# The second layer's input transposed in two steps inside the queries' product, and attention heads and splits in another order

**Profiler page.** The page is one execution under the profiler, slowest core; times in us unless marked ns, Lnnn a source line. Parts: engine busy times, 40 slices in busy tenths (PEclk is TensorE's granted clock), DMA queues, the critical chain, the costliest instruction groups (busy, mean ns, idle before and its releaser), DMA issues.

```text
span 1319.3 us, 20846 instructions
## 1 busy us (share of the span) xinstructions
PE 908.7 (69%) x8853; PEld 612.7 (46%) x8853; DVE 351.8 (27%) x829; ACT 348.2 (26%) x756; POOL 13.6 (1%) x29
## 2 busy tenths in 40 slices
PE   7998986475655756466879868856655566465676
PEld 6886853242333423233679647533423334232345
DVE  5756431010111101011654464210101111010125
ACT  6654331010011001101745644200100111110026
POOL 1000000000000000000000000000000000000000
PEclk9989999797889878888989879988978889788899
DMA  9833699999999999999964136799999999999981
GB/s 352 298 127 131 257 361 417 421 422 422 421 419 418 419 425 420 421 421 387 345 229 155 73 128 252 303 422 422 421 419 419 421 422 418 423 422 421 422 333 48
DMA packets 82779, 457.65 MB, mean 347 GB/s; under 512 B 9320, under 2 KB 11904, under 8 KB 66304
## 3 DMA queue, kind: packets, MB, share of 16 engines
q1 hardware_dynamic: 79920, 453.37, 85.2%
q10 hardware_dynamic: 2768, 2.88, 0.8%
HBM read 455.19 MB, written 1.05 MB: 346 GB/s over the span
## 4 chain that ended last, share of the span: by engine, by line
PE 45%; DMA 39%; DVE 6%; SPq 4%; ACT 3%; issue 3%; DVEq 0%; ACTq 0%
DMA ring<-in_moe_w_up_dram 36%; PE pb L1572 11%; PE pb L1336 8%; PE pb L1318 7%; PE pb L1543 4%; PE pb L1590 4%; SPq L433 3%; PE acc L1355 3%; PE acc L1599 3%; DMA ring<-in_moe_w_down_dram 2%; DMA ring<-in_ple_w_gate_dram 1%; PE pb L1637 1%; PE pb L1499 1%; DVE hT_lo L928 1%; PE pb L1577 1%
## 5 line engine op out<-in xcount | busy, mean ns | idle before, releaser
L1572 PE MATMUL pb<-ring,work 128*32 128x256 f32 x3968 | 285.4, 450 | 243.1 <-DMA ring<-in_moe_w_up_dram 242.6
L1572 PEld LDWEIGHTS pb<-ring,work 128*32 128x32 f32 x3968 | 157.2, 129 | 365.5 <-issue 320.9
L1146 DVE TENSOR_TENSOR work<-work,pb 128x128 f32<-128x128 f32 x64 | 18.4, 288 | 504.8 <-ACT work L776 504.8
L776 ACT ACTIVATE work<-pb 128x128 f32<-128x128 f32 x64 | 17.8, 278 | 480.3 <-PE pb L1572 480.3
L1590 PE MATMUL pb<-ring,work 128*32 128x256 f32 x2048 | 123.8, 382 | 26.9 <-ACT work L778 26.9
L403 DVE TENSOR_TENSOR w_lo<-ring,w_hi 128x512 fp32r<-128x512 f32 x176 | 114.7, 690 | 66.7 <-ACT w_hi L394 66.5
L394 ACT ACTIVATE w_hi<-ring 128x512 fp32r<-128x512 f32 x176 | 104.7, 631 | 88.0 <-PE pb L1318 40.3
L1151 DVE COPY work<-pb 32x256 f32<-32x256 f32 x128 | 54.3, 424 | 180.2 <-PE pb L1590 179.4
L1590 PEld LDWEIGHTS pb<-ring,work 128*32 128x32 f32 x2048 | 63.0, 109 | 69.0 <-ACT work L778 26.8
L783 ACT ACTIVATE work<-pb 32x256 f32<-32x256 f32 x128 | 47.8, 373 | 136.2 <-PE pb L1590 134.6
L1543 PEld LDWEIGHTS pb<-work,hn 128*128 128x128 f32 x512 | 64.2, 205 | 20.4 <-issue 19.5
(11 more groups left out here) (229 smaller groups left out, 959.9 us busy)
## 6 DMA issues: line engine op xcount, KB each, us to landing
ring<-in_moe_w_down_dram SPq DMA_DIRECT2D x64, 2048.0 KB, 29.3
ring<-in_moe_w_gate_dram SPq DMA_DIRECT2D x62, 2048.0 KB, 30.9
ring<-in_moe_w_up_dram SPq DMA_DIRECT2D x62, 2048.0 KB, 30.4
ring<-in_a_w_in_dram SPq DMA_DIRECT2D x7, 2048.0 KB, 16.9
ring<-in_ple_w_gate_dram SPq DMA_DIRECT2D x4, 2048.0 KB, 17.0
ring<-in_w_kv_dram SPq DMA_DIRECT2D x4, 2048.0 KB, 25.7
ring<-in_a_w_o_dram SPq DMA_DIRECT2D x2, 2048.0 KB, 18.7
parked<-in_moe_w_gate_dram SPq DMA_DIRECT2D x2, 2048.0 KB, 12.8
```

The source lines that it names most:

```text
L1572: last = pe.matmul(pb[SLOTS * g:SLOTS * g + SLOTS, 2, 0:256], xg[:, c, at:at + SLOTS], both[:, :, cut:cut + P], start=c == 0, stop=c == NC ...
```

**Starting point.**

- median of 3 runs: 1317.19 us (1316.05 to 1317.41)
- profiled execution: its own time, its span: 1321.44 us, 1319.3 us
- PE busy / DVE busy / ACT busy: 69% / 27% / 26% of the span
- DMA in the six slices of 33 us from 660 to 858 us: 229, 155, 73, 128, 252, 303 GB/s
- DMA in the next twelve slices: 418 to 423 GB/s
- granted TensorE clock 661 to 671, 671 to 707.5, 707.5 to 730, 762 to 770, 770 to 792 us: 0.68, 0.95, 1.00, 0.82, 0.76

**Reference program.**

```python
def chunk_attention(h, w_q, rel_bias, k_pad, v_pad):
    q = (h @ w_q).reshape(B_, S_, B_HEADS, B_HEAD_DIM)
    ...
        s = jnp.einsum('bqhd,bkhd->bhqk', qc, kb).astype(jnp.float32) * ATTN_SCALE + bias
        s = jnp.where(valid, s, NEG_INF)
        w = jax.nn.softmax(s, axis=-1).astype(vb.dtype)
        return jnp.einsum('bhqk,bkhd->bqhd', w, vb)
...
    for i in range(DEPTH):
        if i == N_A_LAYERS:
            kv = rmsnorm(x, kv_norm) @ w_kv
            k_sh, v_sh = jnp.split(kv, 2, axis=-1)
            ...
        h = rmsnorm(x, norm_mix[i])
        if i < N_A_LAYERS:
            mix = hgrn2_mixer(h, lower_bounds[i], a_w_in[i], a_out_norm[i]) @ a_w_o[i]
        else:
            mix = chunk_attention(h, b_w_q[j], b_rel_bias[j], k_pad, v_pad) @ b_w_o[j]
        x = x + mix
        x = x + hier_moe(...)
        x = x + (p[i] @ ple_w_proj[i]) * jax.nn.sigmoid(rmsnorm(x, norm_ple[i]) @ ple_w_gate[i])
```

**Modification.**

`qT_hi` moves from `hn` to a free part of `work`, so the input stays readable. The transposes of stage 3 use banks 2 and 3 in turn: the first two groups (of four) before the queries' product, the third and fourth inside it, after its first and third pieces; ScalarE starts on each group as it is there, and VectorE waits once for both sets of a bank. `parts` no longer waits for two banks in this stage. In the attention, the turns of heads 6 and 7 and the values of head 4 are issued inside the product of values 1; six of the eight pieces of `("b", 8)` are split before `attended(1)`, the other two after head 8's turn, and the first half's output is split after heads 9 and 11.

```diff
@@ -129,7 +129,6 @@
         xs = sb("xs", [P, NT, D])
         hn_at = -(-nc.sbuf_base // 32) * 32
         hn = sb("hn", [P, NT, NC, P])
-        qT_hi = nc.alloc_sbuf_tensor_at("qT_hi", [P, NC, SEQ], F32R, offset=hn_at)
         qT_lo = nc.alloc_sbuf_tensor_at("qT_lo", [P, NC, SEQ], F32R, offset=xs_at)
         parked_at = -(-nc.sbuf_base // 32) * 32
         hT_hi = sb("hT_hi", [P, NC, SEQ], F32R)
@@ -169,6 +168,7 @@
         o_lo = nc.alloc_sbuf_tensor_at("o_lo", [P, HALF_A, SEQ], F32R, offset=work_at)
         mixed_t = ((o_hi, o_lo), (hT_hi[:, HALF_A:], hT_lo[:, HALF_A:]),
                    (hT_hi[:, :HALF_A], hT_lo[:, :HALF_A]), (hT_hi[:, HALF_A:], hT_lo[:, HALF_A:]))
+        qT_hi = nc.alloc_sbuf_tensor_at("qT_hi", [P, NC, SEQ], F32R, offset=work_at + 4 * 4096)
         bench = ring[:, BENCH_SLOT]
 
 
@@ -597,13 +597,12 @@
             def turned_high(stage):
 
                 for b in range(4):
-                    act.wait_ge(tr_ps, 4 * stage + (4 if stage == 3 else b + 1))
+                    bank = 2 + b % 2 if stage == 3 else b
+                    act.wait_ge(tr_ps, 4 * stage + b + 1)
                     for n in STAGE_SETS[stage]:
                         gain, x_hi, _ = sets[n]
-                        if n == 3:
-                            act.wait_ge(ht_ready, split_at(2, 2 * b + 1))
                         for u in range(2):
-                            act.activation(x_hi[:, 2 * b + u], pb[:, b, SEQ * u:SEQ * u + SEQ], ACT.Copy,
+                            act.activation(x_hi[:, 2 * b + u], pb[:, bank, SEQ * u:SEQ * u + SEQ], ACT.Copy,
                                            scale=gains[:, gain, 2 * b + u:2 * b + u + 1]).then_inc(hT_hi_ready, 1)
 
             def plain(n):
@@ -921,11 +920,12 @@
             def turned_low(stage):
 
                 for b in range(4):
+                    bank = 2 + b % 2 if stage == 3 else b
+                    dve.wait_ge(hT_hi_ready, split_at(STAGE_SETS[stage][-1], 2 * b + 1))
                     for n in STAGE_SETS[stage]:
                         gain, x_hi, x_lo = sets[n]
-                        dve.wait_ge(hT_hi_ready, split_at(n, 2 * b + 1))
                         for c in (2 * b, 2 * b + 1):
-                            dve.scalar_tensor_tensor(out=x_lo[:, c], in0=pb[:, b, SEQ * (c % 2):SEQ * (c % 2) + SEQ],
+                            dve.scalar_tensor_tensor(out=x_lo[:, c], in0=pb[:, bank, SEQ * (c % 2):SEQ * (c % 2) + SEQ],
                                                      scalar=gains[:, gain, c:c + 1], in1=x_hi[:, c].bitcast(F32),
                                                      op0=ALU.mult, op1=ALU.subtract).then_inc(ht_ready, 1)
 
@@ -1225,6 +1225,15 @@
                     step.link(dve.tensor_copy(hi, bank))
                     dve.tensor_tensor(lo, bank, hi.bitcast(F32), ALU.subtract).then_inc(ot_ready, 1)
 
+            def split_first_half(a):
+                if a == 0:
+                    dve.wait_ge(qkv_ps, 12)
+                    dve.wait_ge(oa_ready, 2)
+                c = slice(a, a + 2)
+                step.link(dve.tensor_copy(hT_hi[:, c], oT[:, c]))
+                dve.tensor_tensor(hT_lo[:, c], oT[:, c], hT_hi[:, c].bitcast(F32),
+                                  ALU.subtract).then_inc(ot_ready, 1)
+
             dve.wait_ge(late_in, 32)
             dve.wait_ge(bias_mask, 1)
             for h in range(2):
@@ -1239,17 +1248,15 @@
                     if first < n < end - 1:
                         reciprocals(n + 1)
                     turned(n)
+                    if n == HALF_B:
+                        low(dve, ("b", 8), (6, 7))
+                    if n in (HALF_B + 1, HALF_B + 3):
+                        split_first_half(n - HALF_B - 1)
                     if n == first + 4:
                         attended(2 * h)
+                if h == 0:
+                    low(dve, ("b", 8), range(6))
                 attended(2 * h + 1)
-                if h == 0:
-                    low(dve, ("b", 8))
-                    dve.wait_ge(qkv_ps, 12)
-                    dve.wait_ge(oa_ready, 2)
-                    for c in (slice(0, 2), slice(2, 4)):
-                        step.link(dve.tensor_copy(hT_hi[:, c], oT[:, c]))
-                        dve.tensor_tensor(hT_lo[:, c], oT[:, c], hT_hi[:, c].bitcast(F32),
-                                          ALU.subtract).then_inc(ot_ready, 1)
             low(dve, ("b", 9))
             moe(1)
             embed(1)
@@ -1292,6 +1299,18 @@
                             last = pe.transpose(pb[:, b, at:at + P], hn[:, t, c], ident[:])
                     last.then_inc(tr_ps, 1)
 
+            def transposes_in_turns(b):
+
+                if b == 0:
+                    pe.wait_ge(hn_ready, 2 * 3 + 2)
+                elif b >= 2:
+                    pe.wait_ge(ht_ready, split_at(3, 2 * b - 3))
+                for c in (2 * b, 2 * b + 1):
+                    for t in range(NT):
+                        at = SEQ * (c % 2) + P * t
+                        last = pe.transpose(pb[:, 2 + b % 2, at:at + P], hn[:, t, c], ident[:])
+                last.then_inc(tr_ps, 1)
+
             def split_weight(key, u):
 
                 k = PIECES * dense.index(key) + u
@@ -1301,12 +1320,15 @@
 
             def parts(key, c, n):
 
-                pe.wait_ge(ht_ready, max(split_at(n, c), split_at(max(STAGE_SETS[SET_STAGE[n]]), 3)))
+                if SET_STAGE[n] == 3:
+                    pe.wait_ge(ht_ready, split_at(n, c))
+                else:
+                    pe.wait_ge(ht_ready, max(split_at(n, c), split_at(n, 3)))
                 hi, lo = split_weight(key, c)
                 x_hi, x_lo = sets[n][1:]
                 return ((hi, x_hi), (hi, x_lo), (lo, x_hi))
 
-            def by_feature(key, n, banks, free):
+            def by_feature(key, n, banks, free, behind=None):
 
                 for b in range(2):
                     free(b)
@@ -1323,6 +1345,8 @@
                             yield last
                     if c < NC - 1:
                         last.then_inc(piece_used, 1)
+                    if behind:
+                        behind(c)
                 yield last
 
             def by_token(key, n, banks, free, behind=None):
@@ -1612,14 +1636,16 @@
             embed(0)
 
             inject(first=1).then_inc(injected, 1)
-            transposes_by_feature(3)
-
-            def project_qkv(n, free):
+            transposes_in_turns(0)
+            transposes_in_turns(1)
+
+            def project_qkv(n, free, behind=None):
                 kind, first = QKV[n][1], QKV_BANKS[n]
                 project = by_token if kind == 2 else by_feature
+                more = (behind,) if behind else ()
                 if n == 1:
                     pe.wait_ge(ht_ready, split_at(3, NC - 1))
-                for last in project(("b", 2 + n), 2 if kind == 0 else 3, (first, first + 1), free):
+                for last in project(("b", 2 + n), 2 if kind == 0 else 3, (first, first + 1), free, *more):
                     last.then_inc(qkv_ps, 1)
 
             def after_evac(count):
@@ -1670,20 +1696,36 @@
                 if n % 4 == 2:
                     last.then_inc(oa_ps, 1)
 
-            def heads(h, before_last=None):
+            def last_values(n):
+
+                def turns(c):
+                    if c == 1:
+                        turn_probs(n)
+                    elif c == 2:
+                        p_v(n - 2)
+                    elif c == 4:
+                        turn_probs(n + 1)
+
+                pe.wait_ge(s_ready, n + 2)
+                project_qkv(5, free_none, turns)
+
+            def heads(h):
                 base, end = HALF_B * h, HALF_B * h + HALF_B
                 for n in range(base, end, 2):
                     if n + 2 < end:
                         q_k(n + 2)
-                    elif before_last:
-                        before_last()
+                    elif h == 0:
+                        last_values(n)
+                        continue
+                    else:
+                        add_mixed("b", 8, 2, range(0, 4))
                     turn_probs(n)
                     if n > base:
                         p_v(n - 2)
                     turn_probs(n + 1)
                 p_v(end - 2)
 
-            project_qkv(0, free_none)
+            project_qkv(0, free_none, lambda c: transposes_in_turns({0: 2, 2: 3}[c]) if c in (0, 2) else None)
             project_qkv(1, free_none)
             project_qkv(2, after_evac(1))
             project_qkv(3, after_evac(3))
@@ -1691,16 +1733,11 @@
             pe.wait_ge(qkv_ready, 10)
             q_k(0)
 
-            def last_values():
-
-                pe.wait_ge(s_ready, 8)
-                project_qkv(5, free_none)
-
-            heads(0, last_values)
+            heads(0)
             pe.wait_ge(qkv_ready, 12)
             q_k(HALF_B)
 
-            heads(1, lambda: add_mixed("b", 8, 2, range(0, 4)))
+            heads(1)
```

**Effect.** The edit saved 0.57% of the run time.

| | before | after |
|---|---|---|
| median, timed side by side (7 runs each) | 1319.83 us | 1311.15 us (1308.72 to 1315.44) |
| ratio, 95% interval | | 0.9943 (0.992 to 0.9965) |
| span of the profiled execution | 1319.3 us | 1306.9 us |
| transposes' start to the keys' first product done | 46.4 us | 43.2 us |
| last values' product start to the ninth head's scores | 21.9 us | 15.9 us |

The kernel became faster by 0.57%, 7.5 us of 1319.8 (4.6 to 10.6). The 12.4 us between the two profiled spans are more than that: the changed stretch gives 7.7 of them, the router 3.0 and the rest 1.9. Neither of the last two has an instruction that the diff touches. The profiled execution is also the fastest of the seven (1308.72 us, where the median is 1311.15).

A forecast was written before the change was run, and what follows sets the result against it. DMA has room; TensorE's products and the ScalarE and VectorE steps feeding them were taken to set the end. Input 3.9 plus heads 4.6 gave 8.5 us, 1308.7; with 0.5 off for new waits, 1309.2 us, range 1305.8 to 1313.0.

The forecast's parts named there:

- The heads, 4.6 us: From the last values' product on: six weight pieces hide under it, 6.3 us won, 4.6 net after work returning between later heads.
- The input, 3.9 us: Transposes to first product's end: the product starts 6.7 us earlier, waits for weights' low parts, and ends 3.9 us earlier.
- Time saved here should arrive whole at the end: Whole changed chain: the expert stream behind starts when this chain lets it, so the saving should reach the end in full.
- The way to a slower kernel: First product: broken feed keeps TensorE at its lower clock, doubling 11.5 us, ending near 1320; slower overall given 0.02.

**Why the prediction came out near, with one term mis-sized.**

The prediction was 1309.2 us, 8.0 us under 1317.2; measured were 7.5 us (4.6 to 10.6) and a median of 1311.15, with the kernel before at 1319.83 in the same timing. The cause of the measured gain is the new order in the heads: with that part alone the kernel became 7.4 us faster (ratio 0.9944, 0.9927 to 0.996), and with the input's transposes alone 0.9 us (0.9993, 0.998 to 1.0005, an interval that includes no change at all). Of the 7.4 us the traces show 4.4 in the stretches of the heads; where the rest arises is open.

- **The heads, 4.6 us: right in mechanism and size.** The claim was that VectorE had split a weight (4.89 us) and the first half's output (2.1 us) while TensorE stood idle, and that this would go under the values' product. In the changed kernel the ninth head's scores came 15.9 us after the product's start and not 21.9, 6.0 us won where 6.3 had been said. (The sum left 0.2 us for the product of queries and keys behind the copy of the keys; it took 0.97, and the copy itself ended 0.55 us sooner after the product's start than before.) The second half took 1.6 us longer, where 1.7 had been said. With the turns of the probabilities put back behind the product the gap was 17.5 us, as VectorE waits for them in order and reaches the weight only then. With the last two pieces and the splits put back the net changed by 0.4 us: what was moved into the second half is nearly paid again there. So most of the gain is left to the six pieces and to the turns that let them start early; no kernel put the six pieces alone back.
- **The input, 3.9 us: right in kind, too large.** The product was to start 6.7 us earlier and then wait for its weights' low parts, which stand behind all splits on VectorE. It started 6.4 us earlier, and waited. What the sum left out is TensorE's clock. It priced the pieces at 12 matmuls of 0.12 us, 1.44 us; the first piece took 2.93 us, with matmuls 0.21 us apart, which is the lower level (1.2 of 2.4 GHz, granted clock 0.50). So the late transposes came later, the banks behind them too, and the fifth piece started at 675.6 and not 674.6. Four profiled executions ran this code, and three lost more: 1.2 to 1.3 us because the lower clock lasted into the second piece (0.69 to 0.71 granted up to the last transposes, against 0.96 in the fourth), and 1.5 us because the clock fell again a few matmuls behind the 2.62 us stop (0.77 over 7.3 us, against 1.00 over 5.8). From the transposes' start to the end of the first keys' product these four took 45.9, 45.9, 46.0 and 43.2 us, and two executions of the old input code 46.4 and 45.9. The row of before had shown part of this cost: its 288 matmuls took 36.54 us, 2.0 more than 288 at 0.12. Timed alone the new input gave 0.9 us where 3.9 had been said.
- **The stop is the main cause of that, not the idea.** With VectorE's low parts of weight pieces 4 to 7 placed between the second and the third bank, where it had stood idle for 2.5 to 2.7 us, the same stretch with these transposes alone took 40.1 us and the kernel became 5.8 us faster (0.9941 to 0.9972). Of the 5.8 us between this 40.1 and the 45.9 with the stop, the stop is 2.9 and the slow matmuls behind it 1.5; the other 1.4 are slow matmuls ahead of the stop, where both kernels give TensorE the same work, and why one execution had them and the other not stays open. Added to the whole change, the same placing took the gain from 7.5 to 10.6 us; there the intervals overlap, but the stretch shows it, 40.2 us against 43.2.
- **Time saved here should arrive whole at the end: nothing was seen lost.** The sums of the changed stretches in one profile and the timed gains agree within 1.0 us in five of the seven kernels timed. The other two, the heads alone and the turns put back, were timed 2.6 and 2.9 us faster than their stretches say. For the whole change the agreement (7.7 and 7.5 us) is in part luck: its profiled execution was the fastest of seven and the one of four in which the clock did not fall behind the stop.
- **The way to a slower kernel** (the broken feed keeps TensorE at its lower clock through the first product) did not come: the slow spells ended with the first piece or inside the second, and the one behind the stop 3.9 us after it. Its direction was right, and it belonged in the sum as a cost and not in a side case.

The total came near by luck as much as by the mechanism: an input term that was 3 us too large met heads that were timed 3 us above their stretches. What the latter is stays open; the router's stretch, below, varies by as much.

The Trainium skill, in "TensorE: Matmul & The Clock Gate", Part 1, says that the throttled clock is the default and activity releases it, and that the number of slow matmuls differs from run to run for the same kernel. The traces here agree: the matmuls at the lower level (0.21 us apart) stand behind idle time of TensorE and give way to the full clock under work, and the same instructions behind the same 2.62 us stop showed a granted clock of 0.77 in three executions and 1.00 in one.

**What to carry to other kernels.**

When a product is started earlier, follow every operand of every piece: here the input was there in time, and the weight's low part, behind the input's splits in VectorE's own order, made the stop. Look for idle time of that engine ahead of the stop and move the late operand into it; that took the input part alone from 0.9 to 5.8 us. Where the trace of before shows slow matmuls behind an idle time, price them again at the new place, and do not count a gain until the stop behind it is gone. Work that waits in an engine's order behind another engine's step (VectorE at the turns) can be hidden only if that step is issued earlier too.

**What the runs showed of the hardware.**

The router behind the attention runs the same instructions in all eight kernels. It took 21.1 us before and 18.1 in the changed kernel, 21.0 with the input part alone and 18.1 with the heads' part alone, 18.2 with the moved splits put back, 19.8 with the turns behind the values' product, and with the weights' low parts ahead of the late banks 21.1 (whole change) and 19.8 (input part alone). Three executions, from the start of the ranks' matmuls to the end of the second embedding product: the changed kernel, the input part alone, and that part without the stop (chain of waits).

```profile
814.76 0.41 PE pb L1533 x2
...
816.06 3.52 PE pb L1523 x8
```

```profile
820.85 0.63 PE pb L1535 x2
...
823.19 5.40 PE pb L1525 x8
```

```profile
815.19 0.41 PE pb L1536 x2
...
816.49 5.21 PE pb L1526 x8
```

Up to the ranks all three take 13.3 us. Then the ranks take 1.3, 2.3 and 1.3 us (from one row's start to the next) at a granted clock of 1.00, 0.50 and 1.00, and the eight matmuls of the second product 3.52, 5.40 and 5.21 us at 1.00, 0.66 and 0.67. Up to the ranks the clock was 0.87, 0.97 and 1.00: in the first execution the slow spell came earlier, where it cost nothing. Kernels with the new order in the heads stand at each of the three levels (18.1, 19.8 and 21.1), so that order does not set it. It is a difference of up to 3 us between single executions, nearly half of what this change brought; a span of one profile against another would have told 12.4 us where the timing tells 7.5.
